# Expert weights loaded and split in two pieces of 1 MB instead of four of 512 KB

**Trace summary.** How to read it: one execution, slowest core, us unless ns; L and a number is a source line. 1 busy time by engine, 2 the same in 40 slices (tenths; PEclk the granted TensorE clock), 3 DMA queues, 4 the chain that set the end, 5 groups by cost and what they waited for, 6 DMA issues and landing times.

```text
span 1438.3 us, 27680 instructions
## 1 busy us (share of the span) xinstructions
PE 1354.2 (94%) x5912; PEld 995.8 (69%) x5913; DVE 847.8 (59%) x1373; ACT 655.9 (46%) x818; POOL 198.8 (14%) x328
## 2 busy tenths in 40 slices
PE   6699999999999999879999999999999999999955
PEld 6478887878888787456767676767767677767622
DVE  3532456866626777657765657767675655464328
ACT  4382226464222313236654656656565544454201
POOL 1100000000000000312222222222222222222200
PEclk9799999999999999989999999999999999999977
DMA  9323112133726652559976869978897676666094
GB/s 343 100 63 113 59 30 88 59 103 132 249 74 234 218 189 92 191 178 313 333 261 229 302 233 342 352 276 306 300 342 269 233 263 215 231 234 238 33 380 180
DMA packets 104618, 301.24 MB, mean 209 GB/s; under 512 B 20489, under 2 KB 23793, under 8 KB 95618
## 3 DMA queue, kind: packets, MB, share of 16 engines
q1 hardware_dynamic: 78706, 258.09, 51.4%
q0 software_dynamic: 20800, 33.61, 6.8%
q10 hardware_dynamic: 5072, 9.02, 1.8%
HBM read 319.51 MB, written 40.90 MB: 251 GB/s over the span
## 4 chain that ended last, share of the span: by engine, by line
PE 67%; DVE 9%; DMA 9%; issue 5%; ACT 4%; DVEq 4%; ACTq 1%; SPq 0%
PE psum L1507 29%; PE psum L1707 17%; PE psum L1748 10%; DMA gu_raw<-in_exp_w_gu 8%; PE psum L1697 3%; DVE gu_lo L1366 3%; PE psum L1480 2%; ACT gu_hi L916 2%; PE psum L1595 1%; PE psum L1586 1%; DMA ring<-in_ada_w 1%; DVEq L1361 1%; PE psum L1737 1%; DVEq L1363 1%; DVE tmpT L995 1%
## 5 line engine op out<-in xcount | busy, mean ns | idle before, releaser
L1366 DVE TENSOR_TENSOR gu_lo<-gu_raw,gu_hi 128x1024 f32 x212 | 250.1, 1221 | 86.7 <-ACT gu_hi L916 67.7
L916 ACT ACTIVATE gu_hi<-gu_raw 128x1024 f32 x212 | 220.0, 1057 | 112.9 <-issue 58.1
L1748 PE MATMUL psum<-w_dn,mask 128*128 x560 | 251.6, 592 | 0.0
L1707 PE MATMUL psum<-gu_hi,xT_hi 128*128 (+1 forms) x568 | 229.0, 403 | 3.9 <-DVE xT_lo L1356 2.9
L1707 PE MATMUL psum<-gu_hi,xT_lo 128*128 (+1 forms) x568 | 222.8, 392 | 0.0
L1707 PE MATMUL psum<-gu_lo,xT_hi 128*128 (+1 forms) x568 | 222.5, 392 | 0.0
L1748 PEld LDWEIGHTS psum<-w_dn,mask 128*128 128x128 f32 x560 | 105.9, 189 | 106.1 <-issue 100.6
L444 DVE TENSOR_TENSOR w_lo<-ring,w_hi 128x1024 fp32r<-128x1024 f32 x80 | 94.4, 1221 | 84.8 <-ACT w_hi L437 83.2
L1507 PE MATMUL psum<-uT_hi,w_hi 128*128 128x512 f32 x352 | 139.2, 395 | 1.1 <-DVE w_lo L444 1.1
L437 ACT ACTIVATE w_hi<-ring 128x1024 fp32r<-128x1024 f32 x80 | 82.8, 1057 | 123.2 <-PE psum L1507 65.2
L1507 PE MATMUL psum<-uT_hi,w_lo 128*128 128x512 f32 x352 | 137.0, 389 | 0.0
(11 more groups left out here) (297 smaller groups left out, 1939.5 us busy)
## 6 DMA issues: line engine op xcount, KB each, us to landing
gu_raw<-in_exp_w_gu SPq DMA_DIRECT2D x212, 512.0 KB, 6.2
w_dn<-in_exp_w_down SPq DMA_DIRECT2D x70, 1024.0 KB
ring<-in_w_in SPq DMA_DIRECT2D x56, 512.0 KB, 5.1
ring<-in_ada_w SPq DMA_DIRECT2D x32, 512.0 KB, 4.8
ring<-expert_rows SPq DMA_DIRECT2D x8, 1024.0 KB, 8.4
ring<-in_ada_w SPq DMA_DIRECT2D x4, 1024.0 KB, 10.8
scale_w<-in_ada_w SPq DMA_DIRECT2D x4, 1024.0 KB, 14.5
ring<-in_w_branch_b SPq DMA_DIRECT2D x8, 512.0 KB, 5.5
```

What stands on the lines that cost most here:

```text
L916: act.activation(gu_of(gu_hi, order, p), gu_raw[:, PK * p:PK * p + PK], ACT.Copy).then_inc(gu_hi_ready, 1)
L1366: tt(gu_of(gu_lo, order, p), gu_raw[:, PK * p:PK * p + PK], gu_of(gu_hi, order, p).bitcast(F32), ALU.subtract).then_inc(gu_split, 1)
L1707: mm = pe.matmul(moe_bank(GU), rows[:, s % 2, k], w[:, bass.ds(order % 2, 1), k].rearrange("p o n -> p (o n)"), start=(k == 0 and m == 0), ...
L1748: mm = pe.matmul(moe_bank(Y0 + g), hT[:, j], w_dn[:, bass.ds(order % 3, 1), j, g * NC:(g + 1) * NC].rearrange("p o n -> p (o n)"), start=( ...
```

**Timings so far.**

- time, median of 3 runs: 1435.3 us
- profiled execution: 1439.96 us
- its span: 1438.3 us
- TensorE busy (PE): 1354.2 us (94%)
- VectorE busy (DVE): 847.8 us (59%)
- ScalarE busy (ACT): 655.9 us (46%)
- DMA, mean: 209 GB/s
- mean granted TensorE clock: 0.975

**Task.**

```python
def _swiglu(x, w_gu, w_down):
    g, up = jnp.split(x @ w_gu, 2, axis=-1)      # w_gu: 1024 x 512
    return (jax.nn.silu(g) * up) @ w_down        # w_down: 256 x 1024

def group_fn(args):                              # one block of rows of one expert
    xg, e = args
    return _swiglu(xg, w_gu[e], w_down[e])
```

**Change tried.** The expert's gate/up weights go in two transfers of 1 MB, each with its own semaphore, and are split in two pieces of four k tiles. One piece stands ahead of the silu and the gating product, one behind. In the prologue the order is adapted to match.

```diff
+EXPERT_PIECES = 2
+EK = KT // EXPERT_PIECES
...
-        gu_in = [sem(f"gu_in{p}") for p in range(PIECES)]
+        gu_in = [sem(f"gu_in{p}") for p in range(EXPERT_PIECES)]
...
-                sp.dma_start(gu_raw[:, PK * p:PK * p + PK], expert_gu[bass.ds(e, 1), :, PK * p:PK * p + PK].rearrange("o p k f -> p (o k) f")).then_inc(gu_in[p], 16)
+                sp.dma_start(gu_raw[:, EK * p:EK * p + EK], expert_gu[bass.ds(e, 1), :, EK * p:EK * p + EK].rearrange("o p k f -> p (o k) f")).then_inc(gu_in[p], 16)
...
-                    for p in range(PIECES):
-
-                        sp.wait_ge(gu_split, order * PIECES + p + 1)
+                    for p in range(EXPERT_PIECES):
+
+                        sp.wait_ge(gu_split, order * EXPERT_PIECES + p + 1)
                         load_piece(e, p)
...
-                        act.activation(gu_of(gu_hi, order, p), gu_raw[:, PK * p:PK * p + PK], ACT.Copy).then_inc(gu_hi_ready, 1)
+                        act.activation(gu_of(gu_hi, order, p), gu_raw[:, EK * p:EK * p + EK], ACT.Copy).then_inc(gu_hi_ready, 1)
...
                 rows_hi(b + 2, s)
-                expert_hi(b + 2, range(PIECES - 1))
+                expert_hi(b + 2, (0,))
                 silu(b + 1)
-                expert_hi(b + 2, (PIECES - 1,))
+                expert_hi(b + 2, (1,))
...
-                        dve.wait_ge(gu_hi_ready, order * PIECES + p + 1)
-                        tt(gu_of(gu_lo, order, p), gu_raw[:, PK * p:PK * p + PK], gu_of(gu_hi, order, p).bitcast(F32), ALU.subtract).then_inc(gu_split, 1)
+                        dve.wait_ge(gu_hi_ready, order * EXPERT_PIECES + p + 1)
+                        tt(gu_of(gu_lo, order, p), gu_raw[:, EK * p:EK * p + EK], gu_of(gu_hi, order, p).bitcast(F32), ALU.subtract).then_inc(gu_split, 1)
...
                 pick_rows(b + AHEAD + 1)
-                expert_lo(b + 2, range(PIECES - 1))
+                expert_lo(b + 2, (0,))
                 gated_up(b + 1)
-                expert_lo(b + 2, (PIECES - 1,))
+                expert_lo(b + 2, (1,))
...
-                    pe.wait_ge(gu_split, order * PIECES + 2 * PIECES)
+                    pe.wait_ge(gu_split, order * EXPERT_PIECES + 2 * EXPERT_PIECES)
```

More of the change, by code:

```diff
@@ L460, in gu_of @@
         def gu_of(w, order, p):
-            return w[:, bass.ds(order % 2, 1), PK * p:PK * p + PK].rearrange("p o k f -> p (o k) f")
+            return w[:, bass.ds(order % 2, 1), EK * p:EK * p + EK].rearrange("p o k f -> p (o k) f")
         x_rows = x[0].rearrange("(t p) d -> p t d", p=P)
@@ L913, in expert_hi @@
                         if shared_there:
-                            act.wait_ge(sgu_used, p + 1)
+                            act.wait_ge(sgu_used, p + 2)
                         act.wait_ge(gu_in[p], order * 16 + 16)
-                        act.activation(gu_of(gu_hi, order, p), gu_raw[:, PK * p:PK * p + PK], ACT.Copy).then_inc(gu_hi_ready, 1)
+                        act.activation(gu_of(gu_hi, order, p), gu_raw[:, EK * p:EK * p + EK], ACT.Copy).then_inc(gu_hi_ready, 1)
             def silu(n):
@@ L926, in _ @@
             act.nop().then_inc(y_ready, 2)
-            expert_hi(0, range(PIECES))
+            expert_hi(0, range(EXPERT_PIECES))
             rows_hi(0, 0)
@@ L931, in _ @@
             rows_hi(1, 1)
-            expert_hi(1, range(3), True)
+            expert_hi(1, (0,), True)
             shared_gate(3)
-            expert_hi(1, (3,))
+            expert_hi(1, (1,))
             for i, s, b in live_blocks(act):
@@ L1324, in _ @@
             dve.nop().then_inc(first_ready, 1)
-            dve.nop().then_inc(gu_split, PIECES)
+            dve.nop().then_inc(gu_split, EXPERT_PIECES)
             own(tt(slot[:], slot[:], sel[:, 0:1].broadcast_to([P, TT, E]), ALU.add))
@@ L1399, in _ @@
             shared_up(0)
-            expert_lo(0, range(2))
+            expert_lo(0, (0,))
             find_rows(1, 1)
             shared_up(1)
-            expert_lo(0, range(2, PIECES))
+            expert_lo(0, (1,))
             rows_lo(0, 0)
@@ L1411, in _ @@
             find_rows(3, 3)
-            expert_lo(1, range(3))
+            expert_lo(1, (0,))
             pick_rows(AHEAD)
             shared_up(3)
-            expert_lo(1, (3,))
+            expert_lo(1, (1,))
             for i, s, b in live_blocks(dve):
```

**Effect.** New time over old: 1.0593, so slower.

| | before | after |
|---|---|---|
| time, median of 4 runs each | 1436.21 us | 1522.03 us |
| ratio | | 1.0593 (95% interval 1.0559 to 1.0627) |
| profiled execution, and its span | 1439.96 us, 1438.3 us | 1520.67 us, 1518.6 us |
| granted TensorE clock, mean | 0.975 | 0.974 |
| gate/up products, from the start of the first to that of the last matmul | 617.5 to 1362.4 us | 615.8 to 1442.7 us |

The kernel is 86 us slower. In the two profiled executions the difference is 81 us, and the stretch of the expert loop has grown by about 82 us (744.9 to 826.9), so everything was lost there. The mean clock is the same.

What follows compares the result with a forecast made beforehand. TensorE, nearly always busy in the routed experts' loop, was taken as the bound. 1435.3 us plus 69 for the longer split tail minus 15 for shorter gating waits gave about 1490 us, range 1460 to 1530.

Steps and rivals of the forecast that it cites:

- The place and the cause: Routed experts' block loop, TensorE nearly always busy: the doubled last split piece behind the silu delays the next gate/up matmuls.
- more work behind the silu: Last split piece of each fresh expert, behind the silu of the block before: the change doubles it.
- The transfers' sizes matter less: Weight transfers fall from 212 to 106, but no engine waits for their issue; no time was put on this.
- The tail for each expert: Split chain before gate/up ends 1.3 us after the matmuls began before, 53 times: 69 us on TensorE's path.
- The durations: Doubled last piece at 2048 elements: ScalarE's copy estimated at 1.96 us, VectorE's subtraction at 2.29 us.
- the slack: Around 1,000 us, between the last subtraction's end at 1003.74 and its matmuls' start at 1004.05: 0.3 us left.
- The credit of 15 us: Ahead of the gating product: one half (2.3 us) replaces three pieces (3.5 us), regaining 15 of TensorE's 30.9 us wait.
- The way to the other side: Expert loop: scheduling absorbs the longer tail, all 30.9 us of waits go, about 1410 us; chance of over 0.5% faster 0.04.

**Why the prediction was right.**

The measured time lies in the predicted range of 1460 to 1530 us, with its sign and mechanism as argued. The median came 32 us above the likeliest value of 1490: one term of the sum was much too small, a second somewhat too large and taken from the wrong row, and a third was absent.

- The place and the cause were right. The main cause of the 86 us is that the last split piece of a fresh expert, which can start only behind the silu of the block before, was doubled from 2 to 4 k tiles, and that the gate/up product waits for it. TensorE's wait for that subtraction went from 1.0 us to 75.8 us, in 52 waits, one for each fresh expert of the loop. With the four small transfers put back and the large pieces kept, the kernel took 1528.14 us and waited 79.5 us; with the wait for the second half moved into the middle of the product, it took 1458.03.
- The prediction reckoned with more work behind the silu. Part of the cost is also that one large piece lets VectorE start only when ScalarE is through with the whole of it. The kernel before with two of its four small pieces behind the silu, the same amount of work, took 1472.65 us, 34.5 us over the kernel before and not 86.
- "The transfers' sizes matter less": right for the changed kernel, where putting 512 KB back gained nothing. But they are not free in themselves: large transfers with the small pieces kept took 1465.28 us against 1438.13. The two costs don't add. With small pieces the third of them, ahead of the silu, already needs the second transfer, and ScalarE waited 111.9 us for data; in the changed kernel only the first transfer is needed ahead of the silu, and that wait was 61.5 us. That this order is why the costs don't add is argued from the program and these waits; no run shows it alone.
- The tail for each expert was predicted at 1.3 us (69 us in all) and measured 1.7 (87 us in sum). This is the term that was mis-sized most. The durations were near: copy 1.96 us estimated, 1.91 measured; subtraction 2.29 and 2.29. They came out so although the rows of 256 elements that they were drawn from are the silu and the gating product, other operations than the copy and the subtraction. What the sum left out are the hand-overs, the time from one engine's end to the next one's start. It let VectorE start 0.04 us after ScalarE's end and put TensorE's start at the subtraction's end. The trace has 0.25 us from copy to subtraction (1050.04 to 1050.29) and 0.20 from subtraction to matmul (1052.58 to 1052.78). In the kernel before, too, some 0.2 of the 0.3 us between subtraction and matmul must be counted as hand-over; the slack was 0.1.
- The credit of 15 us, for TensorE's shorter wait for the gating product, measured some 10, and was right in kind. But it was taken from a row of 30.9 us that belongs to the weight loads, which run ahead of the matmuls; most of that cost nothing. The row of the matmuls' own idle time, 4.6 us, says too little, as overlapping rows hide short delays. Measured from start to start, the down product and the two transposes behind it ran 10 us longer in sum than undisturbed before the change, and 0.1 us after it.
- Not in the sum were 6 us of slower gate/up products: TensorE's longest wait, of 3.18 us, was followed by a granted clock of 0.50 and a product of 8.41 us instead of 5.57. With 87 - 10 - 1 + 6 us the loop grew by 82 us.
- The way to the other side, that the second half runs early where data is early, could not happen: the silu stands ahead of the piece in ScalarE's order, and ScalarE waited 247.0 us for the gate/up products before it.

On the durations the Trainium skill agrees: its page "VectorE: DVE Perf Modes", section "The TRN2 errata — SBUF-src ops pay a fixed extra latency per instruction", gives (N + 151) / 0.96 ns for a tensor_tensor in fp32, which is 2291 ns for 2048 elements; the trace has 2292. The same section advises large tiles, since the fixed cost is paid once. Here larger pieces saved 7.1 us of VectorE's and 17.2 us of ScalarE's busy time, but they lengthened the path that TensorE waits for, and the kernel lost 86.

**What to carry to other kernels.**

Merging pieces saves fixed costs but lengthens the shortest path through a chain of engines: with one piece, the second engine waits for the whole of the first. Before merging, find the last piece that a bottleneck engine waits for, and count copy, hand-over, subtraction and hand-over against the slack that the trace shows; small pieces belong at that end of the chain, and the consumer should wait for the part it needs first. Don't read what the bottleneck could gain from the idle time of its weight loads, most of which cost nothing (30.9 us here), nor from that of its matmuls alone (4.6): compare the times from start to start of the same work with and without the wait (10 us).

**What the runs showed of the hardware.**

A transfer of 1 MB took hardly longer to land, from issue to landing, than one of 512 KB. In the two kernels that split in two large pieces the median is 5.7 us with 1 MB and 5.4 us with 512 KB, at 198 and 197 GB/s; in the kernel before, with 512 KB, it is 6.2 us, at 209 GB/s. The Trainium skill, page "DMA: Bandwidth & Descriptors", section "Bandwidth", advises transfers of 1 MiB or more for at least 75% of the peak. Here the size brought nothing: 1522.03 us with 1 MB and 1528.14 with 512 KB, in overlapping ranges. With the small split pieces the large transfers lost 27 us; the single raw buffer is then freed and filled by halves, which fits, but was not tested by itself.

TensorE's granted clock fell after a long wait in the loop. Timeline and stretch 968 to 972 us of the kernel after (in the second row us, busy us of PE, PEld, DVE, ACT and POOL, granted clock, DMA share, GB/s):

```profile
964.10 1.14 PE L1699 MATMUL psum<-ident,router 128*128 128x128 f32 x8
968.42 0.79 PE L1709 MATMUL psum<-gu_hi,xT_hi 128*128 x1 [3.18 <-DVE gu_lo L1368]
```

```profile
968.00:972.00 4.00, 3.58 (x9) 2.81 (x10) 2.77 (x9) 1.15 (x1) 2.48 (x4) 0.50 0.71 224
```

The clock of 0.50 is the level of 1.2 GHz, against 2.4. From 960 to 964 us it was 1.00, and from 976 to 980 again. The product after the wait took 8.41 us, where 5.57 is the median. Between 1000 and 1100 us, with waits of 1.4 us each, the clock stayed at 1.00.

A one-element GpSimd operation that reads SBUF was held by VectorE's subtraction. Timeline of the kernel after:

```profile
1050.29 2.29 DVE L1368 TENSOR_TENSOR gu_lo<-gu_raw,gu_hi 128x2048 f32 x1 [2.80 <-ACT gu_hi L918]
...
1051.37 1.25 POOL L648 TENSOR_TENSOR step_word<-ones 1x1 f32<-1x1 f32 x1 [8.03 <-ACT tmp_tok L949]
```

It ends at 1052.62, VectorE's at 1052.58; its median duration is 0.18 us, and its mean went from 204 to 577 ns with the change. Of the 144 such operations in the kernel after, 52 took over 0.3 us, and every one of them ended 0.04 to 0.05 us after the end of a subtraction `gu_lo` that had begun before it. Another 69 lay within a VectorE subtraction that reads PSUM and SBUF (`xT_lo`), and kept their 0.18 us. The Trainium skill, page "SBUF — State Buffer", section "SBUF: two separate sides", says that VectorE with two SBUF inputs and GpSimd reading SBUF exclude each other on a shared port for a whole instruction; this trace agrees with it, in all 52 cases. It cost nothing visible here, as TensorE never waited for GpSimd in the loop.
